# State inputs stored in reading order, lambda made in the first stage, and one Gelu batch in a merged attention and state-space stage

### What is the reference?

```python
z = rmsnorm(x, g_mix) @ w_in                       # D = 2048, four outputs of 1024 columns
q, k, v, u = split(z)
q, k = rope(q), rope(k)
lam = exp(sum(lq1 * lk1)) - exp(sum(lq2 * lk2)) + 0.2
# differential attention, 8 heads; sample tokens also read 2048 past keys and values by pages
w = softmax(q1 k1) - lam * softmax(q2 k2)
attn = subnorm(w @ v)
# S5 state space, 64 groups of 16 channels, 64 complex states each
bu = u @ bbar;  h[t] = l * h[t-1] + bu[t];  y = real(c h) + d * u
y = gelu(y)
y = y * sigmoid(y @ w_glu + b_glu)
x = x + concat(attn, y) @ w_out
# then rmsnorm, a product-key expert mixer (PEER) and the final rmsnorm
```

### Which lines change?

The u units of the first stage go to a scratch tensor ordered by step, channel, group and column, with the sample columns and zero padding in place: each unit leaves in eight stores of 16 partitions instead of one, and the merged stage reads it with eight loads instead of ten. Lambda is made in the first stage. In the head of the merged stage the softmax of the past keys comes before the decay angles. The last quarter's rows, shifted copies, outputs and turns move to later slots. The turns copy without Gelu, and slot 41 applies Gelu to all eight tiles.

```diff
+    qz = at("qz", [P, 8, NS, 32]); zu = [at(f"zu{j}", [P, CL, NCH + 2 * NS]) for j in range(2)]
+    lamv = at("lamv", [P, 4, 64]); lamp = at("lamp", [P, 2, 64])
     kr = [at(f"kr{j}", [P, CHP, 8, P], F32, off=m.x0 + j * CHP * 4096 if j < RING - 1 else None) for j in range(RING)]
     assert m.x0 + 2 * CHP * 4096 <= m.x0 + KT * T * 4
     st_z, kp_in, kp_used = [sem(f"st_z{j}") for j in range(4)], [sem(f"kp_in{j}") for j in range(RING)], sem("kp_used")
...
+                sp.dma_start(lamv[:, j, :], ins["lambdas"][j:j + 1, :].broadcast_to([P, 64])).then_inc(l_in, 16)
 
             def load_chunk(c):
                 b, n = c // (NPG // CHP), c % (NPG // CHP)
@@ -224,8 +228,11 @@
...
                 else:
-                    dst, i = (m.uT, t - U_U) if t < U_K else (m.vT, t - U_V)
-                    act.dma_start(dst[i, :, :], zo[2 + t % 2][:, :]).then_inc(st_z[2 + t % 2], 16)
+                    if t < U_K:
+                        for g in range(8):
+                            act.dma_start(m.uG[:, :, 8 * (t - U_U) + g, :].rearrange("s c n -> c s n"), zu[t % 2][CH * g:CH * g + CH, :, :]).then_inc(st_z[2 + t % 2], 16)
+                    else:
+                        act.dma_start(m.vT[t - U_V, :, :], zo[2 + t % 2][:, :]).then_inc(st_z[2 + t % 2], 16)
 
             for t in range(N_IN):
                 act.wait_ge(m.mm_done, t + 3)
...
                 if t >= 1:
                     store(t - 1)
+                if t == U_U:
+                    act.wait_ge(lam_sums, 1)
+                    act.activation(m.lam[:, 2:4], m.lam[:, 0:2], ACT.Exp).then_inc(lam_exps, 1)
             store(N_IN - 1)
             for z in range(4):
-                act.wait_ge(st_z[z], 16 * 8)
+                act.wait_ge(st_z[z], 16 * (8 if z < 2 else 4 * 8 + 4))
 
         @block.gpsimd
...
+            for j in range(2):
+                pool.memset(zu[j][:, :, :], 0.0).then_inc(pad_done, 1)
             for t in range(N_IN):
                 split_lo(m, pool, t, t % 2)
 
@@ -324,17 +336,22 @@
...
 
             def plain(t, permuted):
-                i = t - U_U if t < U_K else t - U_V + N_U
-                z, s = zo[2 + t % 2], t % 2
+                i, s = (t - U_U if t < U_K else t - U_V), t % 2
                 dve.wait_ge(m.mm_done, t + 3)
-                if i >= 2:
-                    dve.wait_ge(st_z[2 + t % 2], 16 * (i // 2))
                 if permuted:
-                    dve.tensor_tensor(z[:, 0:NS], m.acc[:, s, 0, 0:NS], rs[:, 0:NS], ALU.mult)
-                    v = z[:, NS:T].rearrange("p (s n) -> p n s", s=CL)
+                    dve.wait_ge(pad_done, 2)
+                    if i >= 2:
+                        dve.wait_ge(st_z[2 + s], 16 * 8 * (i // 2))
+                    z = zu[s]
+                    dve.tensor_tensor(z[:, CL - 1, 0:NS], m.acc[:, s, 0, 0:NS], rs[:, 0:NS], ALU.mult)
+                    dve.tensor_tensor(z[:, 0, NS + NCH:NS + NCH + NS], m.acc[:, s, 0, 0:NS], rs[:, 0:NS], ALU.mult)
+                    v = z[:, :, NS:NS + NCH].rearrange("p s n -> p n s")
                     dve.tensor_tensor(v[:, 0:32, :], m.acc[:, s, 0, NS:264].rearrange("p (n s) -> p n s", s=CL), rs[:, NS:264].rearrange("p (n s) -> p n s", s=CL), ALU.mult)
                     x = dve.tensor_tensor(v[:, 32:64, :], m.acc[:, s, 1, 0:256].rearrange("p (n s) -> p n s", s=CL), rs[:, 264:T].rearrange("p (n s) -> p n s", s=CL), ALU.mult)
                 else:
+                    if i >= 2:
+                        dve.wait_ge(st_z[2 + s], 16 * (8 * 4 + i // 2))
...
             for t in range(0, U_U, 2):
                 rope(t, m.qs)
+            dve.wait_ge(l_in, 16 * 4)
+            dve.tensor_tensor(lamp[:, :, :], lamv[:, 0:4:2, :], lamv[:, 1:4:2, :], ALU.mult).then_inc(lam_done, 1)
+            dve.wait_ge(lam_done, 1)
+            dve.tensor_reduce(m.lam[:, 0:2], lamp[:, :, :], AX.X, ALU.add).then_inc(lam_sums, 1)
             for t in range(U_U, U_K):
                 plain(t, True)
+            dve.wait_ge(lam_exps, 1)
+            dve.tensor_tensor(m.lam[:, 4:5], m.lam[:, 3:4], m.lam[:, 2:3], ALU.subtract).then_inc(lam_done, 1)
+            dve.wait_ge(lam_done, 2)
+            dve.tensor_scalar(m.lam[:, 4:5], m.lam[:, 4:5], -LAM0, None, ALU.add).then_inc(lam_done, 1)
             for t in range(U_K, U_V, 2):
...
-ROWS_SLOT = {10: 0, 14: 1, 26: 2, 29: 3}
-SHIFT_SLOT = {12: 0, 16: 1, 28: 2, 31: 3}
+ROWS_SLOT = {10: 0, 14: 1, 26: 2, 33: 3}
+SHIFT_SLOT = {12: 0, 16: 1, 28: 2, 35: 3}
 FIX_SLOT = {18: (1, 2), 19: (3, 4)}
-Y_SLOT = {21: 0, 24: 1, 31: 2, 35: 3}
-TURN_SLOT = {22: 0, 25: 1, 32: 2, 36: 3}
+Y_SLOT = {21: 0, 24: 1, 31: 2, 38: 3}
+TURN_SLOT = {22: 0, 25: 1, 32: 2, 39: 3}
+GELU_SLOT = 41
-RING_ROWS = {0: 32, 1: 36, 2: 56, 3: 60}
-RING_Y = {0: 40, 1: 48, 2: 64, 3: 72}
-RING_TURN = {0: 44, 1: 52, 2: 68, 3: 76}
+RING_ROWS = {0: 32, 1: 36, 2: 56, 3: 68}
+RING_Y = {0: 40, 1: 48, 2: 60, 3: 72}
+RING_TURN = {0: 44, 1: 52, 2: 64, 3: 76}
...
-            for j in range(4):
-                sp.dma_start(lamv[:, j, :], ins["lambdas"][j:j + 1, :].broadcast_to([P, 64])).then_inc(S["masks_in"], 16)
...
-            uv = m.uT[:, :, :].rearrange("a (g c) n -> c (a g) n", c=CH)
             for j in range(CL):
-                s0 = NS + (CL - 1 - j) * NCH
-                sp.dma_start(ug[CH * j:CH * j + CH, :, NS:NC], uv[:, :, s0:s0 + NCH]).then_inc(S["ug_in"], 16)
-            sp.wait_ge(S["ug_zero"], 2)
-            sp.dma_start(ug[0:CH, :, 0:NS], uv[:, :, 0:NS]).then_inc(S["ug_in"], 16)
-            sp.dma_start(ug[P - CH:P, :, NC:NC + NS], uv[:, :, 0:NS]).then_inc(S["ug_in"], 16)
+                sp.dma_start(ug[CH * j:CH * j + CH, :, :], m.uG[CL - 1 - j, :, :, :]).then_inc(S["ug_in"], 16)
...
-            pool.memset(ug[:, :, 0:NS], 0.0).then_inc(S["ug_zero"], 1)
-            pool.memset(ug[:, :, NC:NC + NS], 0.0).then_inc(S["ug_zero"], 1)
...
             load_head(0)
             load_head(1)
+            act.wait_ge(S["max_ready"], 1)
+            act.activation(stT[:, 0:PAST], m.aux[:, :, :].rearrange("p a n -> p (a n)"), ACT.Exp, bias=dsm[:, 1:2], scale=0.125, accum_out=dsm[:, 2:3]).then_inc(S["softmax_exps"], 1)
+            act.activation(stT[:, PAST:PAST + 1], m.acc[:, 1, 0, 0:1], ACT.Exp, bias=dsm[:, 1:2], scale=0.125).then_inc(S["softmax_exps"], 1)
             act.wait_ge(S["params_in"], 48)
             act.activation(f(3), f(2), ACT.Exp).then_inc(S["exps_ready"], 1)
             act.wait_ge(S["exponents_ready"], 1)
             act.activation(f(6), f(4), ACT.Exp).then_inc(S["exps_ready"], 1)
-            act.wait_ge(S["lambda_sums"], 1)
-            act.activation(lam[:, 2:4], lam[:, 0:2], ACT.Exp).then_inc(S["lambda_exps"], 1)
-            act.wait_ge(S["max_ready"], 1)
-            act.activation(stT[:, 0:PAST], m.aux[:, :, :].rearrange("p a n -> p (a n)"), ACT.Exp, bias=dsm[:, 1:2], scale=0.125, accum_out=dsm[:, 2:3]).then_inc(S["softmax_exps"], 1)
-            act.activation(stT[:, PAST:PAST + 1], m.acc[:, 1, 0, 0:1], ACT.Exp, bias=dsm[:, 1:2], scale=0.125).then_inc(S["softmax_exps"], 1)
             act.wait_ge(S["angles_ready"], 1)
             act.activation(f(9), f(7), ACT.Sin).then_inc(S["sines_ready"], 1)
             act.activation(f(10), f(8), ACT.Sin).then_inc(S["sines_ready"], 1)
...
                         tile, s0 = 2 * q + n // 2, 4 * (n % 2)
                         src = ring(RING_TURN[q] + n)[:, 0:4 * NC].rearrange("p (s n) -> p s n", s=4)
                         dst = yg[:, tile, NS:T].rearrange("p (n s) -> p s n", s=CL)
-                        x = keep(RING_TURN[q] + n, dst[:, s0:s0 + 4, :], src[:, :, 0:NCH], ACT.Gelu_apprx_tanh)
+                        x = keep(RING_TURN[q] + n, dst[:, s0:s0 + 4, :], src[:, :, 0:NCH])
                         if s0 == 0:
-                            x = act.activation(yg[:, tile, 0:NS], src[:, 0, NCH:NC], ACT.Gelu_apprx_tanh)
+                            x = act.activation(yg[:, tile, 0:NS], src[:, 0, NCH:NC], ACT.Copy)
                         x.then_inc(S["ring_kept"], 1)
+                if slot == GELU_SLOT:
+                    act.wait_ge(S["ring_kept"], RING_TURN[QP - 1] + 4)
+                    for tile in range(8):
+                        act.activation(yg[:, tile, :], yg[:, tile, :], ACT.Gelu_apprx_tanh)
...
-                    pe.wait_ge(S["ug_in"], 16 * (CL + 2))
+                    pe.wait_ge(S["ug_in"], 16 * CL)
...
+            dve.wait_ge(S["masks_in"], 16 * 2)
+            ch(dve.scalar_tensor_tensor(dsm[:, 4:5], cm[:, 1:2], lam[:, 4:5], cm[:, 0:1], ALU.mult, ALU.add))
+            dve.wait_ge(S["softmax_exps"], 2)
+            ch(dve.tensor_tensor(dsm[:, 2:3], dsm[:, 2:3], stT[:, PAST:PAST + 1], ALU.add))
+            ch(dve.reciprocal(dsm[:, 5:6], dsm[:, 2:3]))
+            ch(dve.tensor_tensor(dsm[:, 6:7], dsm[:, 5:6], dsm[:, 4:5], ALU.mult))
+            dve.tensor_scalar(mm_[:, :], dm[:, :], dsm[:, 6:7], None, ALU.mult).then_inc(S["columns_ready"], 1)
             dve.wait_ge(S["params_in"], 48)
```

(25 more changed lines are left out.)

### Where does the old version spend its time?

The page is one execution under the profiler, slowest core; times in us unless marked ns, Lnnn a source line. Parts: engine busy times, 40 slices in busy tenths (PEclk is TensorE's granted clock), DMA queues, the critical chain, the costliest instruction groups (busy, mean ns, idle before and its releaser), DMA issues. The chain is left out here.

```text
span 3780.2 us, 57577 instructions
## 1 busy us (share of the span) xinstructions
PE 3536.2 (94%) x22880; PEld 3345.4 (88%) x22880; DVE 2086.2 (55%) x3740; ACT 1083.3 (29%) x1181; POOL 1947.7 (52%) x735
## 2 busy tenths in 40 slices
PE   8999967888897999999999999997999999999997
PEld 8988743547897999999999999997999999999997
DVE  4212076426102899975444544453677777777773
ACT  3111032334212232333333333332222222222222
POOL 3333207004334445665655666654676676666762
PEclk9999978898998999999999999998999999999999
DMA  5577676562321224777777777777778878777872
GB/s 215 199 289 297 235 181 222 173 216 103 140 107 71 85 91 163 261 284 277 277 277 285 280 276 276 286 270 284 285 282 305 296 282 301 295 286 293 301 290 95
DMA packets 254404, 891.46 MB, mean 236 GB/s; under 512 B 99057, under 2 KB 132338, under 8 KB 177266
## 3 DMA queue, kind: packets, MB, share of 16 engines
q1 hardware_dynamic: 179026, 548.32, 41.3%
q0 software_dynamic: 36864, 268.45, 17.3%
q10 hardware_dynamic: 38368, 72.83, 5.5%
HBM read 818.45 MB, written 68.71 MB: 235 GB/s over the span
## 5 line engine op out<-in xcount | busy, mean ns | idle before, releaser
L111 POOL TENSOR_TENSOR wl<-raw,wh 128x2048 fp32r<-128x2048 f32 x324 | 1524.5, 4705 | 1353.5 <-ACT wh L107 1353.4
L107 ACT ACTIVATE wh<-raw 128x2048 fp32r<-128x2048 f32 x324 | 620.4, 1915 | 2069.8 <-PE acc L1296 718.8
L1631 PE MATMUL acc<-vh,wh 128*128 128x392 f32 x2048 | 703.8, 344 | 43.7 <-DVEq L1682 21.9
L1294 PE MATMUL acc<-hh,wh 128*128 128x392 f32 x2048 | 709.7, 347 | 5.8 <-POOL wl L111 5.8
L1295 PE MATMUL acc<-hl,wh 128*128 128x392 f32 x2048 | 698.3, 341 | 0.0
L1632 PE MATMUL acc<-vl,wh 128*128 128x392 f32 x2048 | 696.3, 340 | 0.0
L1296 PE MATMUL acc<-hh,wl 128*128 128x392 f32 x2048 | 696.0, 340 | 0.0
L1633 PE MATMUL acc<-vh,wl 128*128 128x392 f32 x2048 | 695.4, 340 | 0.0
L126 PE MATMUL acc<-hh,wh 128*128 128x264 f32 x1984 | 566.8, 286 | 18.2 <-POOL hl L978 17.4
L127 PE MATMUL acc<-hl,wh 128*128 128x264 f32 x1984 | 561.2, 283 | 0.0
L128 PE MATMUL acc<-hh,wl 128*128 128x264 f32 x1984 | 559.7, 282 | 0.0
(11 more groups left out here) (316 smaller groups left out, 3904.0 us busy)
## 6 DMA issues: line engine op xcount, KB each, us to landing
raw<-units SPq DMA_DIRECT2D x324, 1024.0 KB
kr<-cache_k SPq DMA_DIRECT2D x128, 512.0 KB, 6.0
vr<-cache_v SPq DMA_DIRECT2D x128, 512.0 KB, 5.4
expert_acts<-ast ACTq DMA_DIRECT2D x128, 196.0 KB
expert_gates<-gs ACTq DMA_DIRECT2D x14, 1792.0 KB, 6.3
a<-expert_acts SPq DMA_DIRECT2D x32, 784.0 KB
g<-expert_gates SPq DMA_DIRECT2D x32, 784.0 KB
xt<-x_t SPq DMA_DIRECT2D x4, 1040.0 KB, 12.1
```

The costliest lines, as they stand in the source:

```text
L107: act.activation(m.wh[s][:, :, :], m.raw[s][:, :, :], ACT.Copy).then_inc(m.hi_done, 1)
L111: pool.tensor_tensor(m.wl[s][:, :, :], m.raw[s][:, :, :], m.wh[s][:, :, :].bitcast(F32), ALU.subtract).then_inc(m.lo_done, 1)
L1294: pe.matmul(o, m.wh[s][:, k, :], m.hh[:, k, NA:T], start=(k == 0), stop=False)
L1631: pe.matmul(o, m.wh[s][:, 4 * e + d, :], vh[gg][:, e, :], start=(e == 0), stop=False)
```

### What were the times without the change?

| what | us |
| --- | --- |
| time, median of three | 3783.66 |
| the profiled execution, its own time | 3782.0 |
| its span in the profile | 3780.2 |
| PE busy | 3536.2 (94%) |
| DVE busy | 2086.2 (55%) |
| POOL busy | 1947.7 (52%) |
| ACT busy | 1083.3 (29%) |
| last matmuls of the first stage begin | 460.01 |
| first instructions of the merged stage | 464.5 |
| last ACT copy of the merged stage | 869.03 |
| PE busy in the 20 us from 490 | 2.61 |
| DVE busy in the same 20 us | 18.50 |

### What was expected?

The prediction took a chain in the merged stage's head as the bound: maximum, late softmax exponential, columns, then VectorE's run. Terms 6.4 + 4.5 - 4 + 6 - 5 = 8 us gave 3775.7 us, range 3767 to 3783.

### What happened to the run time?

The kernel needs nearly the same time, 0.13% less.

The kernel after takes 3778.91 us, the median of 20 runs (3773.38 to 3782.25), against 3783.24 us for the kernel before in its 20 runs of the same comparison (3778.54 to 3790.16). The ratio is 0.9987 with a 95% interval of 0.9981 to 0.9993, a gain of 4.3 us by the medians, 4.9 by the ratio and 2.6 to 7.2 by its interval. A ratio here compares all runs of a comparison and need not equal the quotient of the two medians. The profiled execution has a span of 3778.9 us, against 3780.2.

The account below looks back on a forecast made before the run.

Parts of the forecast that it names:

- the main term: Head of the merged stage: lambda already made and the softmax exponential first bring the columns about 6.4 us earlier.
- the likelier class: Whole kernel: faster by over 0.2%, chance 0.51, against 0.42 within 0.2% and 0.07 slower by over 0.2%.
- The step that the softmax exponential can start near 468.6: Head of the merged stage: exponential near 468.6 instead of 473.57, columns near 471.8 instead of 478.0, about 6.4 us earlier.
- The step that everything behind them moves forward by that: Merged stage behind the columns: all work, VectorE's long run included, comes about 6.4 us earlier.
- the one on the loads: Slot 1: faster state-input loads remove TensorE's 18.03 page wait but give almost nothing, as VectorE runs until 510.6.
- The sum for the later slots: Later merged stage: rows +4.5, shifted copies -4, table loads +6, Gelu batch -5; a gain of 1.5.
- TensorE's wait behind the copies of the rows: Last quarter's rows: they no longer block ScalarE behind the shifted copies, where TensorE waited; 4.5 us gained.
- The shifted copies: Slot 35: issued there, they hold up the next head's exponentials by an estimated 4 us.
- The Gelu batch: Before the last attention head: eight activations and two table loads, 6.9 us, about 2 hidden by page work, 5 lost.
- the loads that went: Around the four turns: eight table loads of 1.28 us go, four or five on the path, some 6 us gained.
- The step that the 64 small stores of the first stage: First stage: the eight-fold stores of u lie in ScalarE's idle time under a full TensorE, costing zero.
- The way to the other side: Small stores hold up ScalarE's queue or key pages and the batch is not hidden: together 15 us, ending about 3791.

### Why was the prediction right about the gain and its cause, and wrong about its size?

The main cause of the gain is the order of work in the head of the merged stage: lambda already made, and the softmax of the past keys ahead of the decay angles. With this part alone the kernel took 3778.05 us, ratio 0.9987 (0.9978 to 0.9997), the same ratio as the whole change. With everything but this part (the new layout of the state inputs, the moved slots and the Gelu batch) it took 3784.08 us against 3781.94 for the kernel before, ratio 1.0003 (0.9994 to 1.0012). How the gain divides between lambda and the order was not run. The kernel before shows that both were in the way: ScalarE waited 3.04 us for the sums of lambda right before the softmax exponential, whose maximum had been ready since 468.4.

The marks below are from one profiled execution of each kernel. The merged stage runs attention and the state space in 48 slots, six for each of eight heads, counted from slot 0; the first four slots of each head have an exponential on ScalarE, which serves as the mark.

The prediction was 3775.7 us, a gain of 8 with a range of 3767 to 3783; measured were 3778.91 us and a gain of 4.3 (2.6 to 7.2). The side and the main term were right, and the likelier class, a gain above 0.2%, did not come. The range held, but it reached from a gain of 17 down to one of 0.7, so that says little; the predicted 8 lies outside the measured interval. Step by step:

- The step that the softmax exponential can start near 468.6 and the columns it feeds come near 471.8, 6.4 us earlier, held: the exponential started at 468.20, the columns came at 471.33 instead of 478.01, and the exponential of slot 1 led by 6.7. (471.8 is 6.2 before 478.01, not 6.4; the slip is small.)
- The step that everything behind them moves forward by that did not hold in the profiled execution. At the exponential of slot 2 the lead was 3.6, and at the end of the first head 3.0.
- The step whose mechanism failed is the one on the loads: that faster reads of the state inputs take away TensorE's wait of 18.03 for a value page, and that this wait does not matter because VectorE's long run of powers and matrices ends at the same moment. The reads did not end sooner: they moved 2560 KB instead of 2112, with the padding, at 119 to 131 GB/s instead of 118 to 119, and the next page was issued at 506.45 instead of 506.94. TensorE's wait grew to 24.28 and ended at 509.81 instead of 510.64, while VectorE's run ended about 6.7 us earlier, so in slot 2 the page became what was last: VectorE stood idle for 3.12 us for scores that TensorE made behind the page. The scores themselves were slow too, 1.65 us at a granted clock of 0.50 (1.2 GHz), against 0.92 at 1.00 (2.4 GHz) in the kernel with the last quarter back in its old slots, whose page came 1.8 earlier. Two times that coincide are two limits, and the prediction moved only one of them. With reads that reach 128 partitions the page arrived at 494.06 and slot 2's exponential at 516.90, 3.0 earlier than in the kernel after. The time was 3777.4 us, ratio 0.9977 (0.9967 to 0.9986), whose interval overlaps that of the whole change, so that the late page costs time over all runs is suggested and not shown.
- How much this costs on average is less certain than the mechanism. In the five other kernels with the change or parts of it and reads of 16 partitions the page arrived between 503.98 and 508.87; with the new head, slot 2's exponential kept the full lead when it came at 503.98, 506.69 or 508.01, and lost 3.1 when it came at 509.81. In these executions the loss at that mark is between 0 and 3 us.
- The sum for the later slots, a gain of 1.5, did not show, and its terms were mis-sized. In the profiled executions the time from the end of the first head to the stage's last copy went from 316.04 to 316.72, a loss of 0.7; over all runs, everything but the head gives the ratio 1.0003, whose interval reaches from a gain of 2.3 to a loss of 4.5. TensorE's wait behind the copies of the rows, priced at 4.5, was 1.6, 2.8 and 2.9 in the three other kernels with the old slots, and 1.2 in the kernel after, so the move saves 0.4 to 1.7 against those three and 3.3 against the kernel before. The shifted copies, priced at 4, left ScalarE idle for 6.79 at their issue. With the last quarter back in its old slots the kernel took 3778.52 us (ratio 0.9985, 0.9975 to 0.9994), so the move of the slots cannot be told from zero.
- The Gelu batch took ScalarE 4.32 + 2 x 1.28 = 6.9 us, as counted, and put the first exponential of the last head from a lead of 3.5 to a lag of 2.5. But of these 6.0, against a priced 5, only 1.2 were left at the stage's last copy (lead 2.3): by the third slot the lead was back at 2.5, as the kernel before waited 2.3 us in that head for value pages and the kernel after 0.6. With Gelu back in the turns, its eight table loads back and the batch gone, the kernel took 3779.1 us (ratio 0.9990, 0.9981 to 1.0000), about the same. So the loads that went, priced at 6, are worth about what the batch costs, which the trace puts near 1; that is an estimate from one execution.
- How the missing 3 to 4 us divide between the late page and the terms of the later slots stays open, since the intervals are as wide as the shares.
- The step that the 64 small stores of the first stage, eight for each unit of the state inputs, are free held as far as the runs can tell: with the new layout alone the time was 3782.97 us, ratio 1.0001 (0.9992 to 1.0010). The way to the other side, that they would hold up the first stage, did not come; the stage's last matmuls began at 459.73 instead of 460.01.

On the reads, the Trainium skill points the same way as the measurement. Its page "SBUF — State Buffer", section "Door 1: The DMA port swizzle", says that the rate of a transfer depends on how many of 16 ports its partitions reach, that partitions 0 to 15 reach four of them, and gives 104 GB/s for such a transfer of 1 MiB. This trace had 119 to 131 GB/s, somewhat more than those 104, over all transfers while the eight 16-partition reads of 320 KB ran, and 395 with reads over 128 partitions.

With the wide reads the lead over the kernel after was still 1.9 at the end of the sixth head and gone at the end of the seventh. It went at one value page of the seventh head, which arrived at 802.80 instead of 802.16. TensorE had then waited 2.70 us instead of 0.98, and made the next scores in 1.65 us instead of 0.92; the granted clock from 804 to 808 us was 0.50 of full speed (1.2 GHz) against 0.83, a mean between the levels of 1.2 and 2.4 GHz. In this execution the early lead was worth only what that page left of it. What made the page arrive later stays open, and so does how often it does, since each kernel has one trace.

### What carries over to other kernels?

When two waits end at the same moment, ask what the second one will do once the first has moved: a term that ends with another is worth only the distance to the next limit. Here reads reshaped into longer runs, but still landing on 16 partitions, did not end sooner; look at the GB/s of the stretch and at what is queued behind it. Moving table loads and queue times between slots of an in-order engine here mostly moved the stall, so count it at the place where it lands as well as where it leaves, and follow it to the end of the stage: of the 6.0 us that the Gelu batch cost at its own place, 1.2 were left there.

### What was not expected of the hardware?

- Run length hardly mattered, partitions did. With reads of 16 partitions the stretches from 490 to 500 us had 118 to 119 GB/s in runs of 256 bytes (the kernel before) and 119 to 131 in runs of 20 KB (the kernel after). With eight reads of 16 partitions and 20 KB of contiguous data each per partition (64 x 80 x 4 bytes) the median time to landing was 18.7 us; with the same bytes in eight reads of 128 partitions it was 7.6.
- A DMA issue is not always short. Behind the eight reads SP was held 9.24 us at one load of 128 KB and 14.83 us at the next, of 256 KB, though the eight reads themselves were issued in 4.00. With the wide reads the same two issues took 3.00 and 5.23.
- A mask of 1 KB became a limit once the exponential was early. With the head alone VectorE had the exponentials at 469.68 and waited for the mask until 471.06.
- A later page met a lower granted clock. The same scores of slot 2 took 0.92 us at 1.00 (2.4 GHz) with the page at 508.01, and 1.65 at 0.50 (1.2 GHz) with the page at 509.81, after a wait of 24.28.
- A switch of ScalarE's table cost 1.28 us and little else. In the kernel after one copy ends at 835.88, the load starts at 835.90 and the first Gelu at 837.19. The Trainium skill, "ScalarE: Activation LUTs", section "What ACT_TABLE_LOAD costs", gives the same 1283 ns and adds a drain of about 1380 ns; here no such idle time is seen, and the measurement decides.
